# Two row tiles summed on TensorE, statistics on ScalarE, and filler products around the routing

**Profiler page.** The page is one execution under the profiler, slowest core; times in us unless marked ns, Lnnn a source line. Parts: engine busy times, 40 slices in busy tenths (PEclk is TensorE's granted clock), DMA queues, the critical chain, the costliest instruction groups (busy, mean ns, idle before and its releaser), DMA issues.

```text
span 1462.5 us, 16286 instructions
## 1 busy us (share of the span) xinstructions
PE 1263.9 (86%) x5785; PEld 1000.8 (68%) x5785; DVE 992.5 (68%) x1036; ACT 746.1 (51%) x893; POOL 107.6 (7%) x153
## 2 busy tenths in 40 slices
PE   8999998798387999999849999999847799999970
PEld 7878776476366888888647778757645688888850
DVE  2234243466568888888484887867666888888857
ACT  3133233341245777777425565736223577777740
POOL 0001001101200000000030000000020000000003
PEclk9999998999589999999989999999957899999995
DMA  8421110001667999999941211000066799999934
GB/s 300 134 77 58 59 68 30 0 0 34 253 229 278 388 411 395 409 410 375 313 157 35 81 58 58 29 29 0 1 244 244 271 369 405 404 403 401 393 138 172
DMA packets 99215, 296.73 MB, mean 203 GB/s; under 512 B 6964, under 2 KB 33588, under 8 KB 99158
## 3 DMA queue, kind: packets, MB, share of 16 engines
q1 hardware_dynamic: 87638, 254.01, 46.5%
q0 software_dynamic: 6912, 25.17, 4.6%
q10 hardware_dynamic: 4608, 16.78, 2.8%
HBM read 272.87 MB, written 23.07 MB: 202 GB/s over the span
## 4 chain that ended last, share of the span: by engine, by line
PE 71%; DVE 14%; ACT 6%; issue 3%; POOL 2%; DMA 2%; ACTq 1%; SPq 0%; POOLq 0%; DVEq 0%
PE ps L1429 20%; PE ps L1430 19%; PE ps L1431 19%; DVE wl L1154 3%; ACT wh L710 3%; PE ps L1484 2%; PE ps L1610 2%; ACT arena L698 2%; DVE wl L1004 1%; PE ps L1523 1%; PE ps L1507 1%; POOL arena L558 1%; DVE stats L979 1%; POOL rstd L501 1%; PE ps L1496 1%
## 5 line engine op out<-in xcount | busy, mean ns | idle before, releaser
L1154 DVE TENSOR_TENSOR xl<-ring,xh 128x2048 fp32r<-128x2048 f32 x128 | 292.5, 2285 | 26.9 <-ACT xh L710 26.6
L710 ACT CAST xh<-ring 128x2048 fp32r<-128x2048 f32 x128 | 244.1, 1909 | 41.0 <-PE ps L1431 39.8
L1154 DVE TENSOR_TENSOR wl<-ring,wh 128x2048 fp32r<-128x2048 f32 x64 | 146.6, 2291 | 60.5 <-ACT wh L710 58.9
L1429 PE MATMUL ps<-xh,xgTh 128*128 128x512 f32 x376 | 154.3, 410 | 25.9 <-DVE xl L1154 15.6
L710 ACT CAST wh<-ring 128x2048 fp32r<-128x2048 f32 x64 | 122.3, 1910 | 65.6 <-PE ps L1431 47.6
L1430 PE MATMUL ps<-xh,xgTl 128*128 128x512 f32 x376 | 150.0, 399 | 0.0
L1431 PE MATMUL ps<-xl,xgTh 128*128 128x512 f32 x376 | 149.8, 398 | 0.0
L1429 PE MATMUL ps<-xh,wh 128*128 128x512 f32 x288 | 116.3, 404 | 3.8 <-DVE wl L851 3.6
L1431 PE MATMUL ps<-xl,wh 128*128 128x512 f32 x288 | 113.2, 393 | 0.0
L1430 PE MATMUL ps<-xh,wl 128*128 128x512 f32 x288 | 113.1, 393 | 0.0
L1429 PE MATMUL ps<-wh,xh 128*128 128x256 f32 (+1 forms) x256 | 92.1, 360 | 21.1 <-DVE wl L1004 15.8
(11 more groups left out here) (236 smaller groups left out, 2576.0 us busy)
## 6 DMA issues: line engine op xcount, KB each, us to landing
ring<-in_l_moe_w_in SPq DMA_DIRECT2D x128, 1024.0 KB, 7.2
ring<-in_l_moe_w_out SPq DMA_DIRECT2D x64, 1024.0 KB, 7.1
ring<-in_l_w_in SPq DMA_DIRECT2D x22, 1024.0 KB, 5.6
near<-arena ACTq DMA_DIRECT2D x32, 512.0 KB, 6.7
ring<-in_l_w_o SPq DMA_DIRECT2D x10, 1024.0 KB, 4.7
ring<-in_l_mem_wkv SPq DMA_DIRECT2D x4, 1024.0 KB, 9.5
rows<-xrow SPq DMA_DIRECT2D x8, 512.0 KB, 11.0
xrow<-in_x SPq DMA_DIRECT2D x4, 512.0 KB, 5.2
```

The source lines that it names most:

```text
L710: a.copy(wq_h[q % 3], ring[:, slot_of(n), :]).then_inc(wq_a, 1)
L1154: v_.tensor_tensor(wq_l[q % 3], ring[:, slot_of(n), :], wq_h[q % 3].bitcast(F32), ALU.subtract).then_inc(chunks_used, 1)
L1429: t_.matmul(dst, hi, moving_hi, start=first, stop=False)
```

**Starting point.**

| what | value |
|---|---|
| median of 3 runs (lowest, highest) | 1461.39 us (1460.21, 1467.57) |
| profiled execution's own time, its span | 1464.33 us, 1462.5 us |
| busy share of TensorE, VectorE, ScalarE, GpSimd | 86%, 68%, 51%, 7% |
| granted TensorE clock, mean of the span | 0.923 |
| chain that ended last, by engine | PE 71%, DVE 14%, ACT 6% |

**Reference program.**

```python
for i in range(DEPTH):                       # DEPTH = 2
    h = x @ p['w_in']
    mix = stick_breaking(...) or conformer_conv(...)
    mem_out = _memory_attention(mq, mem, p['mem_wkv'])
    y = concat(mix, mem_out) @ p['w_o']
    x = _layer_norm(ALPHA * x + y, ln_g[0], ln_b[0])
    m = _moe_ffn(x, router_w, router_bias, moe_w_in, moe_w_out)   # gate1*expert1 + gate2*expert2
    x = _layer_norm(ALPHA * x + m, ln_g[1], ln_b[1])
```

**Modification.** In the combine, row tiles 1 and 3 are summed by TensorE into PSUM: the row times the identity (before the gathers land), then each gathered row times a diagonal of gates that ScalarE has made during the experts. The sums and the statistics of all four tiles in the combine, and of tiles 2 and 3 after the out-projection, are made by ScalarE in two passes (`Copy` with a sum, `Square` with a sum). VectorE's order of steps is rewritten. In layer 0, two of the four key and value products now stand behind the transposes of row tiles 0 and 1. TensorE gets 15 products a layer around the routing whose result is not read (`keep_busy`), and the logits of tiles 2 and 3 stand behind the last transposes.

```diff
+PE_ROWS = ((1, 3), (1, 3))
+SUM_BANKS = (2, 0)
 ...
+        gate_turn = [kTm[:, 0, :, :].rearrange("p a m -> p (a m)")[:, i * P:(i + 1) * P] for i in range(4)]
 ...
+        def added(layer, t):
+            if t in PE_ROWS[layer]:
+                bank = SUM_BANKS[PE_ROWS[layer].index(t)]
+                return ps[:, bank:bank + 2, :].rearrange("p b n -> p (b n)")
+            return xrow[:, t, :]
 ... ScalarE
+            def row_stats(i, t, rows, scratch):
+                if i:
+                    act.wait_ge(var_a, i)
+                a.activation(scratch, rows, ACT.Copy, scale=-1.0 / D, accum_out=mv[:, t, 0:1]).then_inc(mean_a, 1)
+                act.wait_ge(mean_a, i + 1)
+                a.activation(scratch, rows, ACT.Square, bias=mv[:, t, 0:1], accum_out=mv[:, t, 1:2]).then_inc(var_a, 1)
+            def added_stats(layer, t):
+                if t in PE_ROWS[layer]:
+                    act.wait_ge(sum_mm, added_by_pe(layer, t))
+                else:
+                    act.wait_ge(yg_v, by_dve(layer, t))
+                row_stats(layer * 6 + 2 + t, t, added(layer, t), wh_f[:, 0:D])
+            def residual_stats(layer, t):
+                act.wait_ge(op_v, 2 * t + 2 + layer * 2 * TT)
+                row_stats(layer * 6 + t - 2, t, xrow[:, t, :], arena[:, 4096:4096 + D])
 ...
+                act.wait_ge(gates_v, layer + 1)
+                for n, t in enumerate(PE_ROWS[layer]):
+                    for kk in range(2):
+                        a.activation(gate_turn[2 * n + kk], ident[:, :], ACT.Copy, scale=near_gate[:, kk, t:t + 1]).then_inc(turn_a, 1)
 ...
+                residual_stats(layer, 2)
+                residual_stats(layer, 3)
                 xT_half(layer, 2)
 ...
-                    x_high(1)
+                    kv_out(4)
+                    kv_out(5)
+                for t in range(TT):
+                    if layer == 0 and t == TT - 1:
+                        x_high(1, (0,))
+                    added_stats(layer, t)
+                if layer == 0:
+                    x_high(1, (1,))
+                    kv_out(6)
+                    kv_out(7)
+                    x_high(1, (2, 3))
 ... VectorE, after the out-projection
-                for t in range(2, TT):
-                    add(t)
-                    norm_head(2 * layer, t)
-                    norm_mid(2 * layer, t)
+                add(2)
+                add(3)
+                for t in (2, 3):
+                    norm_variance(layer * 6 + t - 2, t)
+                    norm_scaled(t, xrow[:, t, :])
+                norm_last(2 * layer, 2)
+                norm_last(2 * layer, 3)
 ... VectorE, combine
-                for t in range(TT):
-                    (two gated sums, norm_head, norm_mid)
+                add_outputs(0)
+                scaled(0)
+                scaled(1)
+                norm_last(i, 0)
+                add_outputs(2)
+                scaled(2)
+                norm_last(i, 1)
+                if layer == 0:
+                    x_low(1, 0)
+                scaled(3)
+                norm_last(i, 2)
+                norm_last(i, 3)
+                if layer == 0:
+                    x_low(1, 1)
 ... TensorE
+            def keep_busy(n):
+                for _ in range(n):
+                    t_.matmul(ps[:, 7, :].rearrange("p (a n) -> p a n", a=4), ident[:, :], ones[:, :].unsqueeze(1).to_broadcast([P, 4, P]),
+                              start=True, stop=True)
 ...
+                logits(0)
+                logits(1)
+                x_transpose(2 * layer + 1, 2)
+                pe.wait_ge(op_v, layer * 2 * TT + 8)
+                keep_busy(3)
+                x_transpose(2 * layer + 1, 3)
+                logits(2)
+                logits(3).then_inc(rt_mm, 1)
+                keep_busy(5)
                 pe.wait_ge(pick_v, 1 + layer)
 ...
                 ins.then_inc(pos_mm, 1)
+                keep_busy(2)
 ...
                 table(layer, 0)
+                keep_busy(2)
                 table(layer, 1)
+                keep_busy(3)
                 rows_transpose(0, 0)
 ...
+            def add_outputs(layer):
+                pe.wait_ge(x_final, layer + 1)
+                pe.wait_ge(y_a, E + layer * E)
+                pe.wait_ge(kv_ev, 6)
+                pe.wait_ge(turn_a, 4 * layer + 4)
+                for n, t in enumerate(PE_ROWS[layer]):
+                    for half in range(2):
+                        cols = slice(half * 512, half * 512 + 512)
+                        t_.matmul(ps[:, SUM_BANKS[n] + half, :], ident[:, :], xrow[:, t, cols], start=True, stop=False)
+                for n, t in enumerate(PE_ROWS[layer]):
+                    for k in range(2):
+                        pe.wait_ge(yg_in[2 * t + k], 16 * (layer + 1))
+                        for half in range(2):
+                            cols = slice(half * 512, half * 512 + 512)
+                            ins = t_.matmul(ps[:, SUM_BANKS[n] + half, :], gate_turn[2 * n + k], yg[:, 2 * t + k, cols], start=False, stop=(k == 1))
+                    ins.then_inc(sum_mm, 1)
 ...
                     memory_turn()
-                    for t in range(TT):
-                        kv_product(4 + t, lambda k, cols: (pT4 if k >= 4 else probs)[:, k % 4, cols])
-                        x_transpose(2, t)
+                    kv_of_layer_1(4)
+                    kv_of_layer_1(5)
+                    add_outputs(0)
+                    x_transpose(2, 0)
+                    x_transpose(2, 1)
+                    kv_of_layer_1(6)
+                    kv_of_layer_1(7)
+                    x_transpose(2, 2)
+                    x_transpose(2, 3)
+                else:
+                    add_outputs(1)
```

More of the change, by code:

```diff
@@ L270, in build @@
             sem(n) for n in ("mu_mm", "mu_v", "yc_v", "sq_a", "var_mm", "var_v", "lnv_a", "rsb_v", "z_v", "mix_a"))
+        x_final, gates_v, turn_a, sum_mm, mean_a, var_a = (
+            sem(n) for n in ("x_final", "gates_v", "turn_a", "sum_mm", "mean_a", "var_a"))
         out_done = sem("out_done")
@@ L339, in expert_rows, with added_by_pe, by_dve @@
             return view[bass.ds(e, 1)].rearrange("e p k n -> p (e k) n")
+        def added_by_pe(layer, t):
+            rows = PE_ROWS[layer]
+            return len(PE_ROWS[0]) * layer + rows.index(t) + 1 if t in rows else None
+        def added(layer, t):
[3 more added lines that the diff above has]
+            return xrow[:, t, :]
+        def by_dve(layer, t):
+            before_t = [u for u in range(TT) if u < t and u not in PE_ROWS[layer]]
+            return 2 * ((TT - len(PE_ROWS[0])) * layer + len(before_t) + 1)
         def blk(kb):
@@ L505, in _ @@
                 if layer == 1:
-                    pool.wait_ge(yg_v, 2 * TT)
+                    pool.wait_ge(yg_v, 2 * (TT - len(PE_ROWS[0])))
+                    pool.wait_ge(sum_mm, len(PE_ROWS[0]))
                     g.memset(hpad[:, :, 0:32], 0.0).then_inc(pad_g, 1)
@@ L592, in wo_high, with x_high @@
                 a.copy(out_h[st % 2], wo_raw(layer, st)).then_inc(wo_h_a, 1)
-            def x_high(layer):
-                for t in range(TT):
-                    if layer == 1:
-                        kv_out(4 + t)
+            def row_stats(i, t, rows, scratch):
[13 more added lines that the diff above has]
+                row_stats(layer * 6 + t - 2, t, xrow[:, t, :], arena[:, 4096:4096 + D])
+            def x_high(layer, tiles=range(TT)):
+                for t in tiles:
                     for b in range(2):
@@ L619, in kv_out @@
                 dst = kTm[:, layer, i, :] if kind == 0 else vm[:, layer, i, :]
-                a.copy(dst, ps[:, 4 * (1 - layer) + j % 2, 0:MEM]).then_inc(kv_ev, 1)
+                a.copy(dst, ps[:, j - 4 if layer else 4 + j % 2, 0:MEM]).then_inc(kv_ev, 1)
             kv_out(0)
@@ L994, in norm_mid, with norm_scaled, norm_variance, norm_last @@
                                         op0=ALU.mult, op1=ALU.add).then_inc(row_ready, 1)
+            def norm_scaled(t, rows):
+                v_.scalar_tensor_tensor(out=xrow[:, t, :], in0=rows, scalar=mv[:, t, 0:1], in1=lnp[:, 0, :],
+                                        op0=ALU.add, op1=ALU.mult).then_inc(v_order, 1)
+                own.n = own.n + 1
+            def norm_variance(s, t):
+                dve.wait_ge(var_a, s + 1)
+                v_.tensor_scalar(mv[:, t, 1:2], mv[:, t, 1:2], 1.0 / D, LN_EPS, ALU.mult, ALU.add).then_inc(ln_var, 1)
+            def norm_last(i, t):
+                dve.wait_ge(ln_rs, i * TT + t + 1)
+                own.wait()
+                v_.scalar_tensor_tensor(out=xrow[:, t, :], in0=xrow[:, t, :], scalar=rstd[:, t:t + 1], in1=lnp[:, 1, :],
+                                        op0=ALU.mult, op1=ALU.add).then_inc(row_ready, 1)
             def mix_low(layer, i):
@@ L1132, in slots_and_gates @@
                 step(v_.tensor_copy(near_i[:, :, :], near_f[:, :, :]))
```

(37 more changed lines are left out.)

**Effect.** Run time went down by 0.97%.

The changed kernel takes 1449.21 us (median of 6 runs, 1443.63 to 1452.84), the kernel before on the same chip 1464.59 us (6 runs): a ratio of 0.9903, interval 0.9877 to 0.993. The profiled execution took 1446.41 us.

A forecast was written before the change was run, and what follows sets the result against it. Where the change acts, short chains between engines were taken to bound the kernel, not TensorE's own work. Combine 3 + 3 and routing 11 made 17 us, taken as 14 for fillers starting at the lower clock: 1447 us, range 1436 to 1460.

The forecast's parts named there:

- Combine of layer 1: Last combine: sums of tiles 1 and 3 to TensorE, statistics to ScalarE; about 4 us, 1 us given back, 3 net.
- stores that end close together: End of layer 1's combine: stores now ending close together were to give back 1 us of about 4.
- The 11 us of VectorE work taken away: Combine: VectorE loses 2.6 us of sums on tiles 1 and 3, some 1.8 us of statistics on all four.
- the 1.0 us assumed: Combine statistics on ScalarE: two passes of about 1.0 us a tile.
- Combine of layer 0: Combine between the layers: 3 us expected, with two key and value products ahead of the last transposes.
- The term of the key and value products: Layer 0's combine: two products ahead of the last transposes, the reason given for expecting 3 us there.
- Overlapped statistics: Routing of each layer: statistics of row tiles 2 and 3 overlap, about 2 us earlier.
- Fillers: Routing: hold the clock up; logits and transposes from 9.8 to some 5.5 us, three fillers costing 2.9 us; 3 us net.
- 1 us at the row transposes: Experts' first row transposes, 1.98 us at the lower clock before: 1 us gained in each layer.
- 1.5 us at the first products: First products of the experts, after the routing: about 1.5 us gained in each layer.
- 11 us predicted for the routing: Both layers' routing, 5.5 us each: 3 us net at logits and transposes, 1 at row transposes, about 1.5 at first products.
- 6 us for the combine: Combines of both layers: 3 us expected in each.

**Why the prediction was right in its sum and wrong in three of its steps.**

The prediction was 1447 us and the time 1449.2 us, 0.97% faster (interval 0.7% to 1.23%). The main cause of the gain is that two chains between engines became shorter. Between the out-projection and the first gather of the experts, the trace has 33.6 and 33.4 us before in the two layers and 30.9 and 29.7 us after, together 6.4 us. The combine at the end of layer 1 went from 42.8 to 38.4 us, 4.4 us. With the routing's part alone, its fillers included, the kernel took 1452.6 us (ratio to the kernel before 0.993, interval 0.9906 to 0.9954), with the combine's part alone 1454.9 us (ratio 0.9958, 0.9935 to 0.9982), so each of the two gives a gain by itself. Another 4.5 us of the difference between the traces lie elsewhere, in code that was not changed (below).

- **Combine of layer 1: right, and a little small.** Moving sums to TensorE and statistics to ScalarE was to give 4 us, less 1 us given back by stores that end close together. (The 11 us of VectorE work taken away, from which this was guessed, are 12.4 us by its own terms: two tiles at 2.6 and four at 1.8.) The chain became 4.6 us shorter, and from the end of the last scaling to the end of the span it is 3.2 us after and 3.0 us before, so the stores gave back 0.2 us. ScalarE's two passes took 1.15 and 1.25 us to the end of their separate read of the sum (0.19 us each), more than the 1.0 us assumed.
- **Combine of layer 0: 3 us predicted, none found.** The term of the key and value products that stand ahead of the last transposes was too small: the prediction took 1 us off for them. They ran for 8.4 us in the kernel with the combine alone and held the last transposes back by 5.2 us after the rows were ready. The first product of layer 1 came 50.8 us after the last expert's output there, against 49.1 us before, and 51.0 and 51.1 us in the changed kernel with fewer and with no fillers. In the full change it came at 48.5 us, where the same products ran at the upper clock and took 6.9 us; with the old combine and only the new routing it was 48.4 us, so that trace shows no gain of the combine either.
- **Overlapped statistics, 2 us a layer: about half that.** With the fillers left out, the sigmoid that follows the logits comes 19.5 us after the first residual sum of row tile 2 in layer 0, where it was 22.5 us. The new order alone, with both last transposes ahead of the logits of tiles 2 and 3, gives 1.9 us of that (20.6 us). The 1.1 us that remain are put down to the statistics; they were not run alone. The prediction had not counted the order by itself.
- **Fillers: the step that failed.** These 15 products a layer, whose result is not read, were to hold the clock up. In each layer they were to bring transposes and logits from 9.8 to 5.5 us at a price of 2.9 us (1.4 us net, the rest of the 3 us being the 2 us of the statistics), and to give 1 us at the row transposes and 1.5 us at the first products. They do hold it up: the two logit groups took 3.5 us in place of 7.1 us in layer 0. But without any filler the kernel took 1446.4 us (ratio 0.9877), no more than with them (1449.2 us, ratio 0.9903). The three that stand ahead of the last transposes took 4.5 us in layer 0, at the lower clock mostly, and gave back what the faster logits won: the sigmoid came 20.1 us after the first residual sum with them and 19.5 us without. In layer 1 the logits were at the upper clock without them (3.74 us) and the fillers cost 2.4 us. With those three alone left out, the kernel took 1443.1 us (ratio 0.9869). The row transposes became 0.9 us faster, but TensorE then waits 2.4 us for ScalarE and VectorE, and in layer 0 the first products ran at the lower clock all the same. The experts as a whole took 328.7 and 327.6 us after, 327.7 and 328.1 us before; only with the three left out did layer 0 show 325.1 us in one trace.
- **What stood in for them: code that the change does not touch.** The convolution and out-projection of layer 1 take 275.7 and 275.8 us in two traces of the kernel before and 271.2 us after, at a higher granted clock in two windows of 20 us with pauses of TensorE (0.91 and 0.83 before, 1.00 and 0.91 after). This 4.5 us of the 17.8 us between the traces was in no term of the prediction. It is found in the one trace of every changed kernel, even with the order of transposes and logits alone (272.7 us). What decides it stays open: no run moved that stretch by itself, and of the kernel before only executions of 1463 and 1464 us were traced, while others took as little as 1455 us.

So of 11 us predicted for the routing 6.4 us are in the trace, and of 6 us for the combine 4.4 us. That the sum came near is in part luck: the clock gave 4.5 us elsewhere.

The Trainium skill's page "TensorE: Matmul & The Clock Gate" (Part 1) says that for one and the same kernel the number of products at the lower clock differs between runs, by how the clock gate's watch happens to lie. By that rule the 3.1 us between 6.85 and 3.74 us for the same logits would come and go. The runs agree in part: the mean granted clock of the kernel before differs between its executions, from 0.918 to 0.930, with times from 1467 down to 1455 us. But these logits took 6.85 us in layer 0 and 3.74 us in layer 1 both with no fillers and with those three left out, and the stretch of the convolution came out alike in two executions of the kernel before.

Two limits remain. Through their ratios to the kernel before, the kernels with all, fewer and no fillers cannot be told apart (the intervals overlap); that the three fillers cost is read from the traces, one execution of each kernel. And the start, 351.8 to 360.2 us up to the first residual sum in unchanged code, differs more between executions than most terms here.

**What to carry to other kernels.**

A filler product that outlasts its gap takes back what it wins: before placing it, read when the next operand is ready, and price the filler at the lower clock too, as it may meet that one (here three took 4.5 and 3.6 us, where 2.9 us was reckoned). When a chain between engines sets the time, first look for work in a queue ahead of ready operands (here logits ahead of transposes, then keys and values ahead of transposes); moving it adds no work (here it shortened the chain by 1.9 us a layer, too little to tell in the kernel's time), and putting other work in its place takes the gain back. Cut two traces at the same events and add up the stretches, those of unchanged code too, before a gain is credited to the change.

**What the hardware showed that was not expected.**

- The granted clock in the pauses of the convolution was the same in both traces of the kernel before (0.91 and 0.83 in two windows of 20 us) and higher in the one trace of the changed kernel (1.00 and 0.91), though that code was not changed.
- Upper clock just before a pause did not carry over it: in the changed kernel the row transposes of layer 0 took 1.11 us, TensorE waited 2.4 us, and the products from 397.2 to 402.6 us followed each other at 0.43 us.
- With no fillers in layer 1, logits behind 3.7 us of nothing but transposes, which themselves ran at the lower clock (granted clock 0.50), were at the upper clock (0.96, 3.74 us for 32 instructions).
- A filler (128x512, f32, two instructions) began 0.86 us after the one before it at the upper clock and 1.7 us after it at the lower; the prediction's 0.95 and 1.8 us, from the keys' and values' rows, were near.
